# A decoder layer on eight cores: the order of TensorE's products, one more split query product, and a third buffer for weighted inputs

## The edit

`y` gets a third buffer (it takes the place of `vloc_rows`), and `halo_values` runs for two parts at once after every second `own_values`; the local part runs all own products before the halo ones. The third queries (step 2) join the split products. The first strided step's keys come in front of the fourth queries in the chunk order, its first key half is cut in two around them, and both halves of its keys are rotated before VectorE goes on to the next splits. The last head of the halo projection runs ahead of the turn of x1, and a value product is no longer cut in halves. In the convolution network the turns of blocks a-1 and a stand behind the gate products of a and a+1, and the lists of ScalarE and VectorE follow that order.

```diff
@@ -69,8 +69,8 @@
 
 def chunk_order():
     order = [("k", 0), ("k", 1), ("q", 0), ("k", 2), ("k", 3), ("local", 0)]
-    order += [("q", i) for i in range(1, LOCALS)]
-    order += [("k", LOCALS), ("q", LOCALS)]
+    order += [("q", i) for i in range(1, LOCALS - 1)]
+    order += [("k", LOCALS), ("q", LOCALS - 1), ("q", LOCALS)]
     for i in range(LOCALS + 1, STEPS):
         order += [("q", i), ("k", i)]
     order += [("local", p) for p in range(1, PAIRS)]
@@ -90,7 +90,7 @@
 
 
 SPLIT = [n for n, (what, c) in enumerate(ORDER)
-         if what in ("local", "gate") or what == "k" and c >= LOCALS or what == "q" and (c == 1 or c >= LOCALS)]
+         if what in ("local", "gate") or what == "k" and c >= LOCALS or what == "q" and (c in (1, 2) or c >= LOCALS)]
 SPLIT_AT = {n: m for m, n in enumerate(SPLIT)}
 
 
@@ -296,8 +296,10 @@
             with ExitStack() as raw:
                 vloc_back = sb("vloc_back", [P, D], F32, raw)
             y_odd = at("y_odd", [P, 2, H, J, RES])
-            vloc_rows = at("vloc_rows", [P, D])
-            y = (y_even, y_odd)
+            with ExitStack() as raw:
+                vloc_rows = sb("vloc_rows", [P, D], F32, raw)
+            y_third = at("y_third", [P, 2, H, J, RES])
+            y = (y_even, y_odd, y_third)
         with ExitStack() as feed:
             def ft(name, shape, dt=F32):
                 return sb(name, shape, dt, feed)
@@ -698,11 +700,14 @@
 
                 pe.wait_ge(masked, STEPS)
                 pe.wait_ge(p_stored12, PAIRS)
-                for v, pt in ((vloc_back[:, :], pt_back), (vloc_rows[0:ROWS, :], pt_rows)):
+                by_window = ((vloc_back[:, :], pt_back), (vloc_rows[0:ROWS, :], pt_rows))
+                for v, pt in by_window:
                     begins = pt is pt_back
                     for h in range(H):
                         mm(own_out(h), own_rows(pt[:, h, :, :]), v[:, h * E:(h + 1) * E], start=begins and h % 4 < 2, stop=False,
                            skip_group_check=True)
+                for v, pt in by_window:
+                    begins = pt is pt_back
                     for h in range(H):
                         mm(halo_out(h), halo_rows(pt[:, h, :, :]), v[:, h * E:(h + 1) * E], start=begins and h < 4, stop=False,
                            skip_group_check=True)
@@ -740,7 +745,7 @@
                     pe.wait_ge(y_stored_dve, k + 1)
                 for g in range(2):
                     for h in hs:
-                        last = mm(own_out(h), own_rows(y[k % 2][:, g, h, :, :]), w[:, g, h * E:(h + 1) * E], start=False,
+                        last = mm(own_out(h), own_rows(y[k % 3][:, g, h, :, :]), w[:, g, h * E:(h + 1) * E], start=False,
                                   stop=k == KT - 1 and g == 1, skip_group_check=True)
                 return last
 
@@ -748,7 +753,7 @@
                 w = rows(slot(AT["v", k]))
                 for g in range(2):
                     for h in range(H):
-                        last = mm(halo_out(h), halo_rows(y[k % 2][:, g, h, :, :]), w[:, g, h * E:(h + 1) * E], start=False,
+                        last = mm(halo_out(h), halo_rows(y[k % 3][:, g, h, :, :]), w[:, g, h * E:(h + 1) * E], start=False,
                                   stop=k == KT - 1 and g == 1, skip_group_check=True)
                 last.then_inc(v_done, 1)
 
@@ -763,11 +768,14 @@
             queries(1)
             local_values(0, range(2, 4))
             turn_q(1)
-            for i in range(2, LOCALS):
-                queries(i)
-                scores(i - 1)
-                turn_q(i)
-            strided_keys(LOCALS, 0)
+            queries(2)
+            scores(1)
+            turn_q(2)
+            strided_keys(LOCALS, 0, range(KT // 2))
+            queries(3)
+            scores(2)
+            strided_keys(LOCALS, 0, range(KT // 2, KT))
+            turn_q(3)
             strided_keys(LOCALS, 1, range(KT // 2))
             scores(LOCALS - 1)
             strided_keys(LOCALS, 1, range(KT // 2, KT))
@@ -795,7 +803,9 @@
                 weigh_inputs(k + 1)
                 arrived(AT["v", k])
                 own_values(k, range(H))
-                halo_values(k)
+                if k % 2 == 1:
+                    halo_values(k - 1)
+                    halo_values(k)
 
             def turn_own(half):
                 if half == 0:
@@ -811,6 +821,7 @@
             for half in range(2):
                 own_values(KT - 1, range(4 * half, 4 * half + 4)).then_inc(o_ready, 1)
             turn_own(0)
+            halo_values(KT - 2)
             halo_values(KT - 1)
             turn_own(1)
 
@@ -858,14 +869,13 @@
 
             pe.wait_ge(norm_loaded, 16)
             met_rows(MET_BANK, square(N_MEAN2), small[:, 12:14], ln_stats).then_inc(met, 1)
-            halo_projection(range(3, H - 1))
+            halo_projection(range(3, H)).then_inc(att_ready, 1)
             for part in range(2):
                 pe.wait_ge(ln_done, part + 1)
                 for j in range(2):
                     c = part * CW + j * P
                     last = nc.tensor.transpose(bank[:, XT_BANK + part, j * P:(j + 1) * P], x1[:, c:c + P], ident[:, :])
                 last.then_inc(x1_turned, 1)
-            halo_projection([H - 1]).then_inc(att_ready, 1)
 
             def gate_up(c):
                 n = AT["gate", c]
@@ -883,21 +893,22 @@
                     last = mm(o, x1h[:, k, :], low[:, k, :], start=False, stop=k == KT - 1)
                 last.then_inc(gate_ready, 1)
 
-            def value_up(c, halves=range(2)):
+            def value_up(c):
                 n = AT["value", c]
-                if halves[0] == 0:
-                    arrived(n)
-                    if c >= 2:
-                        pe.wait_ge(value_stored, c - 1)
+                arrived(n)
+                if c >= 2:
+                    pe.wait_ge(value_stored, c - 1)
                 w = cols(slot(n))
-                for k in (k for half in halves for k in ((0, 1, 4, 5), (2, 3, 6, 7))[half]):
+                for k in (0, 1, 4, 5, 2, 3, 6, 7):
                     if c == 0 and k in (0, 2):
                         pe.wait_ge(x1_own, k // 2 + 1)
+                    if c == 0 and k == 2:
+
+                        met_rows(MET_HALO_BANK, square(N_MEAN4), small[:, 22:24], lnh_stats).then_inc(met_halo, 1)
                     for f in range(2):
                         last = mm(bank[f * OWN:(f + 1) * OWN, VALUE_BANK + c % 2, 0:P], x1own[:, k, :], w[:, k, f * P:(f + 1) * P],
                                   start=k == 0, stop=k == KT - 1)
-                if halves[-1] == 1:
-                    last.then_inc(value_ready, 1)
+                last.then_inc(value_ready, 1)
 
             def turn_up(c):
                 pe.wait_ge(gate_stored, c + 1)
@@ -938,38 +949,32 @@
                     last.then_inc(f_ready, 1)
 
             value_up(0)
-            met_rows(MET_HALO_BANK, square(N_MEAN4), small[:, 22:24], lnh_stats).then_inc(met_halo, 1)
-            value_up(1, [0])
             pe.wait_ge(varh_ready, 1)
             mm(bank[:, MET_HALO_BANK, 3:4], square(N_MEAN4), small[:, 24:25], start=True, stop=True).then_inc(met_halo, 1)
-            value_up(1, [1])
-            value_up(2, [0])
+            value_up(1)
             pe.wait_ge(lnh_done, 1)
             for j in range(2):
                 last = nc.tensor.transpose(bank[:, XT_HALO_BANK, j * P:(j + 1) * P], x1_halo[:, j * P:(j + 1) * P], ident[:, :])
             last.then_inc(x1_halo_turned, 1)
-            value_up(2, [1])
+            value_up(2)
             gate_up(0)
             gate_up(1)
             turn_up(0)
             gate_up(2)
+            turn_up(1)
             value_up(3)
             down(0)
-            turn_up(1)
-            turn_up(2)
             for a in range(3, UPS, 2):
                 if a > 3:
                     value_up(a)
                 value_up(a + 1)
                 gate_up(a)
+                turn_up(a - 1)
                 gate_up(a + 1)
+                turn_up(a)
+                down(a - LAG)
                 if a + 1 < UPS - 1:
-                    down(a - LAG)
                     down(a + 1 - LAG)
-                    turn_up(a)
-                    turn_up(a + 1)
-            turn_up(UPS - 2)
-            down(UPS - 4)
             turn_up(UPS - 1)
             down(UPS - 3)
             down(UPS - 2)
@@ -1063,18 +1068,19 @@
             high(0)
             high(1)
             exps(0)
+            high(2)
+            copy_q(1)
             high_inputs(0)
             high_inputs(1)
-            copy_q(1)
+            high_half(3, 0)
             high_inputs(2)
+            copy_q(2)
+            high_half(3, 1)
+            high_inputs(3)
+            exps(1)
+            high(4)
             store_local(0)
-            high_inputs(3)
-            copy_q(2)
-            exps(1)
-            high_half(2, 0)
             copy_q(3)
-            high_half(2, 1)
-            high(3)
             exps(2)
```

(66 more changed lines are left out.)

## What the kernel has to compute

```python
def dilated_attention(h, w_in, w_out):
    qkv = (h @ w_in).reshape(B_, S_, N_GROUPS, 3, HEADS_PER_GROUP, HEAD_DIM)
    q = rotary(qkv[:, :, :, 0], cos, sin) * (HEAD_DIM ** -0.5)
    k = rotary(qkv[:, :, :, 1], cos, sin)
    v = qkv[:, :, :, 2]
    for g, (window, dilation) in enumerate(((128, 1), (512, 4), (2048, 16))):
        o, lse = dilated_window_group(q[:, :, g], k[:, :, g], v[:, :, g], window, dilation)
        ...
    w = jax.nn.softmax(jnp.stack(lses, axis=0), axis=0)
    o = jnp.sum(w[..., None] * jnp.stack(outs, axis=0), axis=0)
    return o.reshape(B_, S_, ATTN_OUT_WIDTH) @ w_out

def conv_ffn(h, w_up, conv_w, conv_b, w_down):
    gate, val = jnp.split(h @ w_up, 2, axis=-1)
    gp = jnp.pad(gate, ((0, 0), (CONV_WIDTH - 1, 0), (0, 0)))
    conv = conv_b
    for t in range(CONV_WIDTH):
        conv = conv + conv_w[t] * gp[:, t:t + S_]
    return (jax.nn.silu(conv) * val) @ w_down

# one layer: 512 tokens, width 1024, 3 groups of 8 heads of 128, d_ff 2816, all float32
x = layer_norm(2 ** 0.25 * x + dilated_attention(x, w_in, w_out), g0, b0)
x = layer_norm(2 ** 0.25 * x + conv_ffn(x, w_up, conv_w, conv_b, w_down), g1, b1)
```

## The kernel as it stood

| | |
|---|---|
| time, median of 3 (lowest, highest) | 332.05 us (331.64, 332.17) |
| time of the profiled execution | 332.25 us |
| its span, slowest core (all cores) | 330.1 us (327.8 to 330.1) |
| TensorE matmul busy | 317.0 us (96%) |
| VectorE busy | 200.7 us (61%) |
| ScalarE busy | 117.6 us (36%) |
| GpSimd busy | 89.8 us (27%) |
| DMA share of 16 engines, 185 to 240 us | 0.98 to 1.02 |
| TensorE waits: for the first weights | 5.1 us |
| TensorE waits: for the last norm's VectorE | 1.2 us |
| TensorE waits: for x1 from VectorE | 0.4 us |
| TensorE waits: at the strided scores, issue | 0.3 us |
| granted TensorE clock, mean, all cores | 0.992 to 0.997 |

### Profiler output for the unedited kernel

The page is one execution under the profiler, slowest core; times in us unless marked ns, Lnnn a source line. Parts: engine busy times, 40 slices in busy tenths (PEclk is TensorE's granted clock), DMA queues, the critical chain, the costliest instruction groups (busy, mean ns, idle before and its releaser), DMA issues.

```text
span 330.1 us, 6484 instructions; the slowest of 8 cores (327.8 to 330.1 us)
## 1 busy us (share of the span) xinstructions
PE 317.0 (96%) x2733; PEld 264.2 (80%) x2733; DVE 200.7 (61%) x356; ACT 117.6 (36%) x226; POOL 89.8 (27%) x55
## 2 busy tenths in 40 slices
PE   3999999999999999999999999999999999999991
PEld 3989977887888878887889988888658986876940
DVE  0234638699795997699679752222446866663344
ACT  1103436551516331561235542222710835333110
POOL 0011352949826385629364000000010000000001
PEclk9999999999999999999999999999999999999998
DMA  7999999999956153343615999999999999999001
GB/s 169 313 331 336 343 324 355 334 321 342 341 196 248 38 216 125 131 138 119 196 61 183 339 321 341 338 342 343 336 350 294 329 339 325 338 343 339 7 2 32
DMA packets 13292, 84.32 MB, mean 255 GB/s; under 512 B 1616, under 2 KB 2384, under 8 KB 4048
## 3 DMA queue, kind: packets, MB, share of 16 engines
q1 hardware_dynamic: 13184, 83.78, 75.5%
q10 hardware_dynamic: 80, 0.13, 0.1%
HBM read 83.64 MB, written 0.26 MB: 254 GB/s over the span
## 4 chain that ended last, share of the span: by engine, by line
PE 72%; issue 23%; DMA 2%; DVE 1%; POOL 0%; SPq 0%; POOLq 0%; DVEq 0%
PE bank L587 9%; PE bank L588 9%; PE bank L589 9%; PE bank L743 5%; PE bank L569 3%; PE bank L604 3%; PE bank L613 3%; PE bank L614 3%; PE bank L615 2%; PE bank L751 2%; PE bank L684 2%; PE bank L685 2%; PE bank L686 2%; PE bank L827 2%; PE bank L541 2%
## 5 line engine op out<-in xcount | busy, mean ns | idle before, releaser
L1196 DVE TENSOR_TENSOR ring_low<-ring,wh 128x1024 fp32r<-128x1024 f32 x36 | 59.9, 1692 | 18.3 <-ACT wh L1007 18.2
L1007 ACT ACTIVATE wh<-ring 128x1024 fp32r<-128x1024 f32 x54 | 54.0, 1048 | 11.7 <-DMA ring<-in_w 9.9
L1498 POOL TENSOR_TENSOR ring_low<-ring,wh 128x1024 fp32r<-128x1024 f32 x18 | 50.4, 2820 | 8.7 <-ACT wh L1007 8.7
L587 PE MATMUL bank<-inputs,wh 128*128 128x512 f32 x128 | 51.6, 403 | 0.1
L588 PE MATMUL bank<-inputs,wh 128*128 128x512 f32 x128 | 50.6, 396 | 0.0
L589 PE MATMUL bank<-inputs,ring_low 128*128 128x512 f32 x128 | 50.5, 395 | 0.0
L1512 POOL TENSOR_TENSOR krot<-krot 128x512 f32<-128x512 f32 x16 | 25.8, 1613 | 39.7 <-DVE krot L1226 39.7
L1030 ACT ACTIVATE p<-p,stats 128x128 f32<-128x128 f32 (+1 forms) x24 | 9.9, 414 | 58.3 <-DVE stats L1259 58.3
L587 PEld LDWEIGHTS bank<-inputs,wh 128*128 128x128 f32 x128 | 24.0, 188 | 6.1 <-issue 1.0
L589 PEld LDWEIGHTS bank<-inputs,ring_low 128*128 128x128 f32 x128 | 24.1, 188 | 5.9
L588 PEld LDWEIGHTS bank<-inputs,wh 128*128 128x128 f32 x128 | 24.1, 188 | 5.1
(11 more groups left out here) (185 smaller groups left out, 632.9 us busy)
## 6 DMA issues: line engine op xcount, KB each, us to landing
ring<-in_w SPq DMA_DIRECT2D x53, 1024.0 KB, 16.7
later<-in_w SPq DMA_DIRECT2D x17, 1024.0 KB, 16.5
xnat<-in_xnat SPq DMA_DIRECT2D x1, 2048.0 KB, 29.2
norms<-in_norms SPq DMA_DIRECT2D x1, 1793.0 KB, 10.9
xrest<-in_xt SPq DMA_DIRECT2D x2, 632.0 KB, 24.1
ring<-in_first SPq DMA_DIRECT2D x4, 256.0 KB, 6.1
ring<-in_w SPq DMA_DIRECT2D x2, 512.0 KB, 9.5
later<-in_w SPq DMA_DIRECT2D x2, 512.0 KB, 26.0
```

Source lines behind the costliest of these rows:

```text
L587: mm(o, high[:, k, cs], inputs[:, :, 0, k, :], start=k == 0, stop=False)
L1007: act_(wh[m % SPLITS][:, hs], slot(n)[:, hs], ACT.Copy).then_inc(high_ready, 1)
L1196: tt(slot_low(n)[:, hs], slot(n)[:, hs], wh[m % SPLITS][:, hs].bitcast(F32), ALU.subtract).then_inc(low_dve, 1)
L1498: add(slot_low(n)[:, hs], slot(n)[:, hs], wh[m % SPLITS][:, hs].bitcast(F32), ALU.subtract).then_inc(low_pool, 1)
```

## A guess before measuring

TensorE was taken to bound the kernel, busy 317.0 of 330.1 us. Terms 0.7 - 0.3 + 0.4 + 0.7 + 1.2 + 0.3 gave 3.0 us off 332.05, taken as 2.85: 329.2 us, range 327.8 to 331.0.

## Timing with the edit

New time over old: 0.9889, so faster.

The changed kernel takes 328.38 us (median of 4, 327.7 to 328.7) where the kernel before takes 332.02: a ratio of 0.9889, 95% interval 0.9870 to 0.9908, or 3.64 us less. A second series of the same kernel gave a ratio of 0.9882 (0.9860 to 0.9905). In some executions of either kernel the cores of one die or of both show a lower granted clock (0.84 to 0.95) and the time is longer; all times and ratios here are of the other executions.

A forecast was written before the change was run, and what follows sets the result against it.

The forecast's parts named there:

- Halo pairs: Halo value parts: pairing drops four changes between own and halo products, the local part two, about 0.12 us each: 0.7 us gained.
- Turns among gates: Convolution network: moving turns from behind down products to between gates saves 0.3 us for each of four pairs, 1.2 us.
- Head of the halo projection: Ahead of x1's turn: the last halo head, moved there, fills the 0.4 us wait for x1, gaining 0.3 us.
- Third queries: Third query product: split form takes 2.75 us where plain takes about 3.45, saving 0.7 us.
- Gaps ahead of the strided keys and scores: First strided step: earlier key rotation removes 0.3 us standing at the scores; with a little before the step, 0.4 us gained.
- Changes between plain and split products: First strided step: cutting it into more pieces adds two or three such changes at about 0.1 us each, 0.3 us lost.
- The way to end slower: First 60 us: ScalarE held at strided keys delays query copies and input splits; 3 to 4 us waits, 333.0 us; slower 0.06.

## Looking back

### Why the prediction was right, and where its steps missed

It forecast 329.2 us, faster; 328.4 was measured, inside its range of 327.8 to 331.0. The gain was 3.64 us (interval 3.1 to 4.3) where 2.85 was forecast: the mechanism was right, and the sum came out low because a loss that it took off did not come, two gains were larger, and a reserve was not needed.

**The main cause.** TensorE's stream sets this kernel's time (96% busy, 1.4 us of waits for other engines late in the kernel), and the change shortens that stream in four places and lengthens it in none: 1.21 us in the first 75 us, 0.87 in the halo value parts, 0.33 ahead of the convolution network and 1.18 in it, read on two cores, one of each kernel, that began equally late. Put back one at a time, the turns of the convolution network cost 1.14 us of the chip's time, the halo pairs 0.70 (and 0.87 in their stretch) and the early part 1.08. These three and the 0.33, which was read from the traces and not undone by itself, add up to 3.25 of the 3.64 us; the rest is within the intervals.

**What a change of order saves.** The gain in the halo parts, and by the count below most of the one in the convolution network, are the same thing: fewer changes between matmuls whose stationary operand is of another width class (all 128 or 68 columns, 64 columns, or 4). Each costs TensorE about 0.12 us. The forecast spoke of a gap of 0.17 us at each such change and counted 0.12 net, which is the right size. With the own and halo products of the changed kernel cut in pieces and mixed, which makes 18 more of these changes among plain float32 products only, its stretch from the first weighing to the output projection grew by 2.38 us, 0.13 us each. The Trainium skill, TensorEngine Tiling (Array Packing), Tiling Modes, Key Properties, says that switching the tiling mode, not just the tile, drains TensorE; by that rule, if 128 or 68 columns, 64 and 4 are three modes, the traces agree: down to value product, both of 64 columns, 0 extra (3.48 us for 16 matmuls of 0.43 us a pair), down to turn, 64 to 128 columns, 0.11 extra (3.59 us).

**Halo pairs: right in kind, one change too few.** The forecast said four changes of width dropped by putting the halo products of two parts together and two in the local part, 0.7 us. Two parts in a row had six changes (to own, halo and weighing, twice); with own, weigh, own, halo, halo, weigh they have five. Three such pairs drop three; the local part drops two, and the last two parts, where own follows own and halo follows halo, another two. That makes seven, and the stretch measured 0.87 us less (40.73 to 39.86 us), 0.12 us each.

**Turns among gates: right in size, not in its parts.** Forecast 1.2 us, from 0.62 us for two turns behind a down product and 0.16 for one between two gates; measured 1.18. A period of two blocks went from 13.6 to 13.3 us. It had changes at value to gate, gate to down, down to turn and turn to value; it has value to gate and turn to down now, since gate product (68 columns) and turn (128) are of one class, and down and value product (64) are of another. Over the whole stage there are 8 changes of width fewer, 19 before and 11 after; at 0.12 us each that is an estimate of 0.96 of the 1.18 us, and the rest was not taken apart. A turn between two gates costs more than the forecast's 0.16 us: two gate products with it take 5.93 us and without it 5.68, 0.25 more; the first step of the gate product behind it is 0.20 us where the steady one is 0.12.

**Head of the halo projection: right.** Moving the last head ahead of the turn of x1 should bring 0.3 us by filling a wait of 0.4 us; the stretch up to the first value product became 0.33 us shorter (12.96 to 12.63), and of the wait 0.17 us are left, behind the turn. There is one change of width fewer here too. This part was not put back by itself, and the uncut value product beside it changed nothing (6.84 us before and after).

**Third queries: right in the product.** Forecast 0.7 us for the split form, measured 0.64 (3.45 to 2.82 us). With the queries plain again the chip's time rose by 1.2 us; the stages of that run account for 0.3 us on the median core and 0.6 on one that doesn't wait, and the rest is not explained.

**Gaps ahead of the strided keys and scores: too small.** Forecast 0.4 us. On the same two cores the turn ahead of the keys went from 0.43 to 0.20 us, and the one ahead of the strided scores, with the keys rotated early, from 0.54 to 0.22: 0.55 us.

**Changes between plain and split products: wrong.** The forecast took off 0.3 us for two or three more changes of kind, at 0.1 us each. The cuts cost nothing on balance: the 48 matmuls of this step take 0.21 us longer in four pieces than in two (11.43 to 11.64 us), but the scores and turns around the pieces are shorter by as much (0.14 in one group of scores, 0.09 in two turns). Such a change is not free in itself: the first step of the strided keys behind a turn is 0.31 us where the steady one is 0.23, 0.08 more, while the plain fourth queries follow the strided keys after one steady step. But the cuts only moved where these steps fall. This 0.3, the 0.15 held back for waits in the weight stream, 0.15 of the gaps and 0.17 of the halo parts make up the missing 0.8 us.

**The way to end slower.** The forecast feared that ScalarE, held at the strided keys' first half until the local values release its buffer at 43.2 us, would make TensorE wait 3 to 4 us. New waits are there, but of 0 to 1.8 us a core, and on six of eight cores of this execution it is the arrival of the weights that holds ScalarE. On core 1 of the changed kernel, the worst one (ACT is ScalarE, DVE VectorE, POOL GpSimd):

```profile
43.26 1.06 ACT L1012 ACTIVATE wh<-ring 128x1024 fp32r<-128x1024 f32 x1 [1.44 <-DMA ring<-in_w]
...
44.25 1.28 POOL L1522 TENSOR_TENSOR inputs<-xrest,inputs 128x512 fp32r<-128x512 f32 x1
44.35 2.25 DVE L1204 TENSOR_TENSOR ring_low<-ring,wh 128x1024 fp32r<-128x1024 f32 x1 [0.38 <-ACT wh L1012]
...
45.35 0.34 PE L628 MATMUL bank<-ident,qrow 68*128 68x68 f32 x2 [0.39 <-ACT qrow L1022]
...
46.70 0.47 PE L589 MATMUL bank<-inputs,wh 128*128 128x512 f32 x1 [1.01 <-issue]
```

ScalarE starts at 43.26, released by the DMA of the weights; VectorE's low part runs from 44.35 for 2.25 us, beside a busy GpSimd; and TensorE, ready after the turn at 45.35 (0.39 us late itself, as the query copy stands behind that work on ScalarE), starts at 46.70 after 1.01 us of "issue". On core 4, which got its first weights 2.2 us later:

```profile
43.49 1.06 ACT L1012 ACTIVATE wh<-ring 128x1024 fp32r<-128x1024 f32 x1 [0.97 <-PE bank L688]
...
45.42 1.47 DVE L1204 TENSOR_TENSOR ring_low<-ring,wh 128x1024 fp32r<-128x1024 f32 x1
...
46.80 0.31 PE L628 MATMUL bank<-ident,qrow 68*128 68x68 f32 x2
...
46.99 0.47 PE L589 MATMUL bank<-inputs,wh 128*128 128x512 f32 x1
```

Here ScalarE was released by TensorE at 43.49, the low part is done at 46.89, and TensorE comes to it at 46.99, 0.19 us behind the start of the turn; with the third queries plain this step was 0.12, so even this core may wait a little.

On the six cores where the chunk's arrival released ScalarE it did so at 41.9 to 43.3 us, and the longest wait fell on an early core (core 1, second keys at 12.48 us, stretch 33.23 us), none or hardly any on the two latest (14.7 us, 31.45). This is a tendency and not a rule: the slowest core of the same execution (14.07 us, 32.05) lost 0.6 us in the stretch, and in the second series only two cores were released by the weights, while two others took 0.3 and 0.4 us longer without it (31.73 and 31.88). So the runs do not show that the time of the chip escapes these waits. That it gained 3.64 us where the stages of the median cores add up to 3.3 is no evidence for it either, as the interval begins at 3.1.

### What to carry to other kernels

On a kernel bound by TensorE with no idle time in sight, look at the distance from start to start across each change of stationary width, and put groups of the same width side by side: 0.12 us a change, here 7 changes in one stage and two a period in another. Here a transposition belongs next to full-width products, and a 64-column product next to another one. Count the changes one by one, as the order before and after gives them. And compare stages between cores that started equally late: here the start of the second keys differed by 2.7 us between cores, and one stretch by 1.8 us.

### What was not expected of the hardware

- TensorE pays for a change of stationary width: between 4 and 64 columns, both plain float32, 0.13 us (2.38 us for 18). A change of kind at full width cost less: 0.00 from split keys to plain queries, 0.08 from a turn to split keys. Own and halo products differ in the output partitions that they write as well as in columns; no run took these apart.
- VectorE's subtractions took longer beside GpSimd. In the changed kernel's trace the subtraction of 128x1024 took VectorE 1.21 to 1.23 us in all 138 cases without a GpSimd instruction beside it, and 1.21 to 3.44 in the 166 cases with one. In the first part it was 1.22, 1.47 or 2.25 us, and GpSimd's of 128x512 took 1.28 or 2.28; on core 1 VectorE's 2.25 us lie over a GpSimd one of 1.28, on core 4 VectorE's 1.47 lie beside one of 2.28. The Trainium skill, GPSIMD Engine Reference, Specifications, says that GpSimd's SBUF interfaces are shared with VectorE and contend with VectorE instructions that have two SBUF inputs; both subtractions read two, and the trace agrees. No run here took this apart.
- On 2 of 8 cores of the changed kernel (4 of 8 in its second series) the paired halo products behind the turn of the own rows took 2.10 to 2.15 us and not 1.86. On the slowest core TensorE stood for 0.21 us ("issue") ahead of the last two of these 64 weight loads; nothing shown releases it, and the cause is open.
